# Giving up an 8 KB buffer for a deeper weight ring and more gather slots in a hybrid decoder layer on eight cores

**Profile.** The page is one execution under the profiler, slowest core; times in us unless marked ns, Lnnn a source line. Parts: engine busy times, 40 slices in busy tenths (PEclk is TensorE's granted clock), DMA queues, the critical chain, the costliest instruction groups (busy, mean ns, idle before and its releaser), DMA issues.

```text
span 673.5 us, 6699 instructions; the slowest of 8 cores (662.8 to 673.5 us)
## 1 busy us (share of the span) xinstructions
PE 474.0 (70%) x2670; PEld 265.2 (39%) x2670; DVE 261.0 (39%) x435; ACT 159.6 (24%) x266; POOL 123.3 (18%) x127
## 2 busy tenths in 40 slices
PE   3899799896899999999998477774254333333333
PEld 2676576555786666664654121231140000000000
DVE  2773576211565353523211000024658433333333
ACT  2453456112483333315231000112011000000000
POOL 6802201000000000100000001003724533432410
PEclk9999989599799999999999565577567555555555
DMA  8999999957889999999999999999999999999995
GB/s 246 343 336 310 334 335 344 325 188 227 313 268 295 337 340 345 340 325 339 343 342 344 328 338 341 338 345 332 334 344 339 346 328 337 334 338 346 341 339 222
DMA packets 30767, 216.95 MB, mean 322 GB/s; under 512 B 3709, under 2 KB 3717, under 8 KB 4752
## 3 DMA queue, kind: packets, MB, share of 16 engines
q1 hardware_dynamic: 20880, 146.74, 64.9%
q0 software_dynamic: 9856, 69.79, 30.5%
HBM read 216.24 MB, written 0.27 MB: 321 GB/s over the span
## 4 chain that ended last, share of the span: by engine, by line
PE 43%; DMA 41%; DVE 8%; ACT 3%; issue 3%; POOL 2%; SPq 0%; POOLq 0%; DVEq 0%; ACTq 0%
DMA place<-in_peer_v,index 18%; PE ps L981 9%; DMA raw<-in_w_co 7%; PE ps L965 7%; PE ps L966 6%; PE ps L967 6%; DMA raw<-in_peer_wq 4%; DMA raw<-in_w_in 4%; DMA third<-in_peer_u,index 3%; DVE w_lo L609 3%; PE ps L1062 3%; PE ps L1007 2%; PE ps L1154 2%; PE ps L1118 2%; DMA third<-in_peer_v,index 2%
## 5 line engine op out<-in xcount | busy, mean ns | idle before, releaser
L609 DVE TENSOR_TENSOR w_lo<-raw,w_hi 128x1024 fp32r<-128x1024 f32 x64 | 82.6, 1301 | 66.4 <-ACT w_hi L434 65.3
L965 PE MATMUL ps<-w_hi,hn_hi 128*128 128x512 f32 x224 | 94.8, 423 | 10.5 <-DVE w_lo L609 10.5
L966 PE MATMUL ps<-w_lo,hn_hi 128*128 128x512 f32 x224 | 90.5, 404 | 0.0
L967 PE MATMUL ps<-w_hi,hn_lo 128*128 128x512 f32 x224 | 90.2, 403 | 0.0
L434 ACT ACTIVATE w_hi<-raw 128x1024 fp32r<-128x1024 f32 x64 | 67.5, 1058 | 61.9 <-PE ps L967 51.7
L981 PE MATMUL ps<-raw,hg 128*32 128x512 f32 x384 | 70.2, 692 | 8.7 <-DMA raw<-in_peer_wq 8.7
L1154 PE MATMUL ps<-place,picked 128*32 128x512 f32 x120 | 27.7, 996 | 48.1 <-DMA place<-in_peer_v,index 39.4
L981 PE MATMUL ps<-raw,stat 128*32 128x512 f32 x256 | 44.9, 800 | 18.7 <-DMA raw<-in_w_co 18.7
L965 PEld LDWEIGHTS ps<-w_hi,hn_hi 128*128 128x128 f32 x224 | 43.9, 196 | 32.6 <-DVE w_lo L609 11.6
L1007 PE MATMUL ps<-four,y 128*128 128x32 f32 x192 | 32.0, 317 | 31.0 <-ACT y L470 26.9
L401 POOL TENSOR_TENSOR sqo<-h 128x128 f32<-128x128 f32 x8 | 3.9, 485 | 265.0 <-DVE h L676 265.0
(11 more groups left out here) (216 smaller groups left out, 531.7 us busy)
## 6 DMA issues: line engine op xcount, KB each, us to landing
raw<-in_w_in SPq DMA_DIRECT2D x40, 1024.0 KB, 16.7
raw<-in_w_ckv SPq DMA_DIRECT2D x32, 1024.0 KB, 15.8
raw<-in_w_out SPq DMA_DIRECT2D x16, 1024.0 KB, 11.8
raw<-in_w_cq SPq DMA_DIRECT2D x16, 1024.0 KB, 16.5
raw<-in_w_co SPq DMA_DIRECT2D x16, 1024.0 KB, 28.8
raw<-in_peer_wq SPq DMA_DIRECT2D x16, 1024.0 KB, 28.8
natural<-in_x_rows SPq DMA_DIRECT2D x4, 512.0 KB, 11.7
natural<-in_mem POOLq DMA_DIRECT2D x2, 1024.0 KB, 13.9
```

The lines of the kernel that those rows point to most:

```text
L609: TT(w_lo[:, at], raw[:, at], w_hi[:, NTH_UNIT[b, r] % NH].bitcast(F32), ALU.subtract).then_inc(lo_done, 1)
L965: pe.matmul(o, sh, wh, start=(k == 0), stop=False)
L966: pe.matmul(o, sh, wl, start=False, stop=False)
L967: ins = pe.matmul(o, sl, wh, start=False, stop=(k == KC - 1))
```

**Starting point.**

- median of 3 runs: 673.25 us (672.87 to 673.45)
- the profiled execution: 675.31 us
- its span, slowest core (4): 673.5 us
- spans of the 8 cores: 662.8 to 673.5 us
- PE busy: 474.0 us, 70% of the span
- DVE busy: 261.0 us, 39%
- ACT busy: 159.6 us, 24%
- POOL busy: 123.3 us, 18%
- moved by DMA: 216.95 MB, mean 322 GB/s

**Reference program.**

```python
hn = rmsnorm(h, norm_mix_g); z = hn @ w_in            # 2048 x 5120
u, v = gelu(z[..., :2048]) split                      # spatial gating, 8 heads of 128
out_sgu = u * (tril(sgu_w) @ rmsnorm(v) + sgu_b)
q, k = rmsnorm per head of 64; vd = z[..., last 1024] # differential attention, 8 heads
out_diff = (softmax(q1 k1 + bias) - lam * softmax(q2 k2 + bias)) @ vd, rmsnorm
h = h + concat(out_sgu, out_diff) @ w_out             # 2048 x 2048
q = rmsnorm(rmsnorm(h) @ w_cq); k, v = rmsnorm(mem) @ w_ckv   # 4 heads of 512
h = h + softmax(q k) @ v @ w_co
q = rmsnorm(h) @ peer_wq                              # 8 heads, two halves of 128
s, i = top16(q . keys) per half; top16 of the 16 x 16 sums -> idx, g = softmax
h = h + sum_k g[k] * gelu(h . U[idx[k]]) * V[idx[k]]  # U, V: 16384 x 2048 rows
```

**Modification.** The buffer `vd` is gone. What was in it goes elsewhere: `hot`, `toep` and `ctx_g[0]` into `logit`, the cross-attention's small arrays into `bias`, `copies` into the first 8 KB of `second`. The 8 KB make `RAW` 22, so the ring has eleven places of 1 MB and load i waits for load i - 11. The gather slots become 11: four in `place`, two in `second`, one in `third`, three in `raw` (the three places whose last loads are units 2 to 7 of `p1`, the list `spare`), and the first 8 KB of `second`, which is put last since `copies` are there. The result row leaves from `y` in place of `raw`. POOL waits for the end of `p1` ahead of the gathers, in place of the end of `y3`.

```diff
-RAW = 20
+RAW = 22
-SLOTS = 9
+SLOTS = 11
...
-        vd = sb("vd", [P, 2, 1024])
-        slots = [a[:, n * D:(n + 1) * D] for a, many in ((place, 4), (second, 3), (third, 1)) for n in range(many)]
-        slots.append(vd[:].rearrange("p m c -> p (m c)"))
-        copies = vd[:].rearrange("p m c -> p (m c)").rearrange("p (k c) -> p k c", c=P)
+        spare = [t % (RAW // WIDE) for t in range(len(STREAM) - RAW // WIDE, len(STREAM) - 8)]
+        slots = [a[:, n * D:(n + 1) * D] for a, which in ((place, range(4)), (second, (1, 2)), (third, (0,))) for n in which]
+        slots += [raw[:, WIDE * n:WIDE * (n + 1)].rearrange("p s c -> p (s c)") for n in spare]
+        slots.append(second[:, 0:D])
+        copies = second[:, 0:D].rearrange("p (k c) -> p k c", c=P)
...
-        hot, toep = vd[0:BUCKETS + 1, 0, 0:2 * SPAN], vd[0:DIFF_H, 1, 0:2 * SPAN]
+        flat = logit[:].rearrange("p a b -> p (a b)")
+        hot, toep = flat[0:BUCKETS + 1, 0:2 * SPAN], flat[0:DIFF_H, 2 * SPAN:4 * SPAN]
...
-        cross = vd[:, 0]
+        cross = bias[:].rearrange("p a b c -> p (a b c)")
...
-        ctx_g = [a.rearrange("p (k t) -> p k t", t=2 * OWN) for a in (vd[:, 1], second[:, 2048:3072])]
+        ctx_g = [a.rearrange("p (k t) -> p k t", t=2 * OWN) for a in (flat, second[:, 2048:3072])]
...
-        res = raw[:, 0, 0:NB]
+        res = y[:, 0]
...
-            pool.wait_ge(used, AT["y3", UNITS - 1] + 1)
+            pool.wait_ge(used, AT["p1", UNITS - 1] + 1)
```

**After the run.** The kernel needs nearly the same time, 0.41% less.

The change is faster: 670.84 us median against 673.48 us for the kernel before on the same chip, ratio 0.9959 with a 95% interval of 0.9944 to 0.9974, which is 2.8 us (1.8 to 3.8). The forecast was 3.1 us.

A forecast was written before the change was run, and what follows sets the result against it. From 208 us on, bytes left over the DMA rate bound the kernel. The ring's 3.1 us and zero for all other terms took 673.25 to 670.1 us (-0.46%), range 668.0 to 672.6 us.

The forecast's parts named there:

- The term of the ring: Eleven places for ten: one MB less left to bring from 208 us on, at 338 GB/s 3.1 us less, counted once.
- The term of the slots, of the moves and of the keys: Eleven gather slots for nine, moved buffer contents, and keys issued on SP behind a weight load: zero change each.
- Rival 2: More gain from gather slots or a more even finish: up to 1.6 + 1.0 us more, about 668 us; chance 0.13.
- Rival 1: At the memory rows, up to 3.1 us later, the gain is lost: 673.2 us; no-change chance 0.13, including a half-sized tilt.
- Where PE runs dry: PE uses up the ring's loads and first waits long near 363 us, where it did at 360 us before.
- the prediction's sign: Sign of being right: PE's first long wait for `w_co` comes about 3 us later on the span.
- Rival 3: The split of DMA rate between paired cores tilts, so the slowest core ends later: median 675.6 us; slower chance 0.08.
- C: The megabytes of weight loads PE has used at 208 us; claimed not to move with the deeper ring.
- From 208 us to the end: From the last gap's end at 208 us, the time is bytes left divided by the DMA rate, 338 GB/s.

The follow-up runs named there:

- the two cuts: Kernel before with 2.1 MB of weight loads left out, PE's work the same: in block u0 679.48 us, ratio 0.9978; in block w1 676.31 us, ratio 0.9932.

**Why the prediction was right, and where it was not.**

- *The term of the ring.* Forecast 3.1 us; 2.8 us for the whole change (4.1 us, 2.5 to 5.7, the second time) and for the ring alone, and 3.0 and 3.4 us for each place in the other direction. The rule behind it, that the last gap's end with one MB more in the ring counts and nothing ahead of it, holds by the two cuts and by the unchanged second gap.
- *The term of the slots, of the moves and of the keys.* Forecast zero each; 0.9988 and 1.0006, each give or take about 1.5 us, and SP not stopped. Rival 2 had the slots bring up to 2.6 us; the slots alone bring 0.8 us (-0.7 to 2.4), and on the cores that kept their clock the ring alone brings 2.7 of the 2.8 us of the whole, so it falls.
- *Rival 1.* The memory rows are on the chain as before, 11.23 us. It falls.
- *Where PE runs dry.* The prediction had this near 363 us, where it was at 360. The 360 was a misreading: at 360.01 us begins the chain's piece of a load that lands at 377.44 us, while PE of core 4 first waits over 1 us for a weight load until 368.60 us:

```profile
368.60 1.06 PE L981 MATMUL ps<-raw,second 128*32 128x512 f32 x8 [1.17 <-DMA raw<-in_w_ckv]
```

  In the changed kernel, on core 5, the first such wait ends at 371.30 us, 2.7 us later. The cores of one kernel differ in this by 9 us, and by their clock; in the three groups of the table below the mean goes from 368.0 to 370.1, from 366.7 to 369.3 and from 360.7 to 364.3 us. So the shift of about 3 us is as forecast, and the time itself was 8 us off, which nothing in the sum used. By loads of `w_co` alone, as the prediction's sign has it, these two cores show no shift (371.16 and 371.30 us), since core 4 met its first long wait one load earlier. PE's waits for `w_co` from 360 to 448 us sum to 18.7 us before and 18.1 us after.
- *Rival 3, and what sets the slowest core.* I put the 8.0 us between core 4 and its neighbour down to how the pair divides its rate. That reading is wrong, and the tilt did not come: in the changed kernel cores 4 and 5 move 336 and 337 GB/s from 208 to 640 us. Windows of the kernel before, from 0 to 210 and 208 to 640 us, core 4, then core 5:

```profile
0.00:210.00 210.00, 179.50 (x1039) 128.70 (x1040) 98.37 (x142) 88.98 (x135) 38.11 (x45) 0.93 0.90 297
208.00:640.00 432.00, 284.93 (x1594) 136.71 (x1592) 151.41 (x280) 70.90 (x128) 83.31 (x80) 0.72 1.00 338
```

```profile
0.00:210.00 210.00, 181.18 (x1077) 129.50 (x1078) 103.03 (x147) 91.34 (x137) 38.36 (x45) 0.95 0.93 309
208.00:640.00 432.00, 279.99 (x1571) 132.91 (x1569) 148.55 (x279) 67.89 (x126) 80.50 (x82) 0.71 0.99 338
```

  After 208 us both move 338 GB/s. At 210 us core 4 has moved 62.4 MB and core 5 64.9; 2.5 MB / 338 GB/s = 7.5 us of the 8.0. The fastest core but one, core 1 (663.3 us), has moved 66.2 MB. The cores differ in C, in how far PE has come when the last gap ends, and that goes with the clock. From 104 to 144 us, core 1 and then core 4:

```profile
104.00:144.00 40.00, 37.49 (x188) 22.86 (x187) 14.64 (x25) 14.38 (x27) 1.89 (x1) 1.00 0.95 331
```

```profile
104.00:144.00 40.00, 37.49 (x162) 23.35 (x160) 14.05 (x23) 13.39 (x24) 1.90 (x1) 0.83 0.86 294
```

  Both were busy for 37.49 us, but core 4 at a mean granted clock of 0.83 made 162 matmuls and core 1 at 1.00 made 188, and it issued its memory rows at 148.3 us for core 4's 155.3. That the clock alone makes the difference in C was not tested apart. Sorted by the clock in this window, the eight cores of the two profiled executions can be compared like with like:

| clock, 104 to 144 us | cores, before / after | MB moved by 208 us | mean span, us |
|---|---|---|---|
| 0.83 | 2 / 2 | 62.0 / 63.2 | 672.3 / 669.6 |
| 0.87 | 2 / 5 | 63.2 / 64.1 | 669.0 / 668.2 |
| 1.00 | 4 / 1 | 64.8 / 65.3 | 664.5 / 663.3 |

  In each group the changed kernel has moved more by 208 us and ends sooner. But seven of its cores had the lower clock there, for four before, so the mean of the eight spans did not fall at all (667.6 and 667.9 us). Core 5 after, beside core 4 before, has 1.2 MB more at 208 us, 3.6 us, and loses most of it again by 336 for 338 GB/s over the 456 us that follow (0.9 MB); its span is 1.7 us shorter. The forecast had 338 unchanged; why this pair went at less was not tested.
- *"From 208 us to the end" without a stop* holds on most cores. In some executions there is one short hole more, between the last weight loads and the first gathers. In the trace of the ring alone on core 0 it is this window:

```profile
460.00:464.00 4.00, 1.15 (x8) 0.19 (x8) 0.83 (x5) 0.00 (x0) 1.98 (x2) 0.64 0.53 225
```

  It is worth 1.9 us there. The weight ring does not reach it, since all loads have been issued by then.

The Trainium skill, "HBM Reference", section "Specifications (TRN2)", gives about 358 GB/s a core with both cores of a pair streaming. The traces have less: 338 in the bound stretch, before and after, as the mean of eight cores on the first chip, and 335 to 336 on another. For the price of a place the two figures give 3.1 and, as an estimate, 2.9 us, and the measured 2.8 us (1.8 to 3.8) cannot tell these apart.

**What to carry to other kernels.**

A deeper prefetch ring is worth its extra bytes divided by the DMA rate, once, and only if two things hold: the DMA engines stand still with the ring full at some time, and from the last such time to the end they do not stop. So look for the last gap in the DMA share, ask who was busy in it, and count what the buffers hold when it ends; bytes saved ahead of it are worth nothing, as long as the engines that fill the gap do not wait for them (here 0.6 us, give or take 0.9, for 2.1 MB). Buffers in the full stretch need only be enough to bridge its longest wait; past that they lengthen the queue. And where the cores differ, compare the bytes that each has moved when the last gap ends before looking for contention.

**What the runs showed of the hardware.**

- Neighbouring cores in full stretch move 338 GB/s each. One beside an idle neighbour moved 410. The last core of a pair has this only in its last few us (core 4 of the kernel before: 420 GB/s from 660 to 664 us), so it matters little here.
- A gather issue that begins while DVE is in a dot takes 2.82 us for 0.94; the dot that began at 477.54 us ends at 479.83 and the issue at 480.65 us. Three more issues behind it take 2.65 to 2.81 us in the same way. The DMA engines do not stop for it: their share from 476 to 504 us is 0.99.
- Weight loads of half the size, in pieces of 4 KB for 8 KB, were brought at about 200 GB/s for some 4 us, with the engines' share at 0.95, where whole ones go at 336. Whether the size of the pieces or that of the loads does it is open.
